# A hybrid encoder layer on one core: scores ahead of transposes in the attention, and the output projection in half columns between the last joins

**Profile.** One profiled execution on the slowest core, in us unless ns is written; L12 is line 12 of the kernel. 1 busy time (PEld: TensorE's weight loads), 2 busy tenths in 40 slices (PEclk: granted clock), 3 DMA queues, 4 the chain that ended last, 5 costly groups with the idle time before them and its releaser, 6 DMA issues.

```text
span 787.3 us, 12953 instructions
## 1 busy us (share of the span) xinstructions
PE 673.3 (86%) x5464; PEld 451.2 (57%) x5464; DVE 355.0 (45%) x618; ACT 193.7 (25%) x372; POOL 90.4 (11%) x122
## 2 busy tenths in 40 slices
PE   3999999899997768889878589999999999999700
PEld 2777776677775436788877234557445444444200
DVE  0407999346277344566665314544411211121158
ACT  0303110664452332223323502211101111111031
POOL 1000000000001004445450000000201101100050
PEclk9999999899998698999999689996899999999955
DMA  9212112111104000100063100019499999997473
GB/s 317 69 51 84 55 53 57 52 54 54 54 1 167 1 1 2 57 3 5 4 220 126 49 1 27 27 53 388 128 347 363 368 366 378 370 367 272 135 241 120
DMA packets 29654, 107.94 MB, mean 137 GB/s; under 512 B 8976, under 2 KB 12176, under 8 KB 25248
## 3 DMA queue, kind: packets, MB, share of 16 engines
q1 hardware_dynamic: 18136, 79.18, 28.7%
q10 hardware_dynamic: 7848, 14.86, 5.1%
q0 software_dynamic: 3616, 13.11, 4.6%
HBM read 92.49 MB, written 14.65 MB: 136 GB/s over the span
## 4 chain that ended last, share of the span: by engine, by line
PE 71%; DVE 19%; issue 3%; DMA 3%; ACT 2%; POOL 0%; DVEq 0%; POOLq 0%; SPq 0%; ACTq 0%
PE ps L1566 16%; PE ps L2132 14%; PE ps L1936 7%; PE ps L2142 7%; DVE r_unit L967 7%; PE ps L1786 2%; PE ps L1772 2%; DVE r_unit L983 2%; PE ps L2110 2%; DMA r_x<-in_xT 1%; PE ps L1907 1%; PE ps L1809 1%; PE ps L1956 1%; PE ps L1582 1%; PE ps L1622 1%
## 5 line engine op out<-in xcount | busy, mean ns | idle before, releaser
L1566 PE MATMUL ps<-r_x 128*128 128x288 f32 x800 | 201.6, 414 | 13.1 <-DMA r_x<-in_xT 13.1
L1566 PEld LDWEIGHTS ps<-r_x 128*128 128x128 f32 x800 | 154.8, 194 | 58.0 <-issue 14.6
L2132 PE MATMUL ps<-r_unit,mix 128*128 128x512 f32 x256 | 112.5, 592 | 0.0
L2132 PEld LDWEIGHTS ps<-r_unit,mix 128*128 128x128 f32 x256 | 47.4, 190 | 53.6 <-issue 53.6
L2142 PE MATMUL ps<-r_unit,mix 128*128 128x512 f32 x128 | 57.6, 593 | 0.9 <-DVE mix L1422 0.9
L1427 DVE TENSOR_TENSOR mix<-r_proj,ps 128x256 f32<-128x256 f32 x16 | 6.7, 420 | 104.6 <-ACT r_proj L885 104.6
L967 DVE SCALAR_TENSOR_TENSOR r_unit<-r_unit,par 128x606 f32<-128x606 f32 x60 | 51.0, 850 | 2.1
L566 POOL DMA_INDIRECT r_unit<-x_rows,block_tokens x16 | 16.0, 1002 | 256.5 <-PE ps L2110 128.2
L700 ACT COPY r_proj<-ps 128x288 f32<-128x288 f32 x25 | 10.0, 399 | 131.4 <-PE ps L1566 131.4
L2142 PEld LDWEIGHTS ps<-r_unit,mix 128*128 128x128 f32 x128 | 24.2, 190 | 31.3 <-issue 30.1
L1936 PE MATMUL ps<-r_gdn,mix 128*128 128x512 f32 x64 | 31.5, 629 | 8.0 <-DVE mix L1216 8.0
(11 more groups left out here) (367 smaller groups left out, 982.0 us busy)
## 6 DMA issues: line engine op xcount, KB each, us to landing
r_unit<-in_w_gu SPq DMA_DIRECT2D x16, 2048.0 KB, 9.7
r_unit<-in_w_dn SPq DMA_DIRECT2D x16, 1024.0 KB, 10.9
r_x<-in_w_in SPq DMA_DIRECT2D x25, 512.0 KB, 3.5
slots_y<-mix ACTq DMA_DIRECT2D x16, 512.0 KB, 9.5
r_x<-in_xT SPq DMA_DIRECT2D x2, 1152.0 KB, 13.2
r_gdn<-in_w_out SPq DMA_DIRECT2D x4, 512.0 KB, 5.6
r_proj<-in_x_tok SPq DMA_DIRECT2D x4, 512.0 KB, 5.2
r_proj<-in_w_out SPq DMA_DIRECT2D x4, 512.0 KB, 6.7
```

The costliest lines, as they stand in the source:

```text
L1566: last = mm(ps[:, 2 * (j % 2) + h, 0:HALF], wring[j % RING][:, k], xT[:, k, h * HALF:(h + 1) * HALF], start=(k == 0), stop=(k == KD - 1))
L2132: last = mm(ps[:, 2 + x], xbT[x][:, k], wgu[x][:, k], start=(k == 0), stop=(k == KD - 1))
```

**Timings so far.**

- median of 3 runs: 791.08 us (784.62, 791.08, 791.16)
- the profiled execution: 789.23 us, of which 787.3 us span from first to last instruction
- PE busy: 673.3 us (86% of the span)
- DVE, ACT, POOL busy: 355.0, 193.7, 90.4 us
- granted TensorE clock, mean: 0.922 of 2.4 GHz
- the chain that ended last: PE 71%, DVE 19%, issue 3%, DMA 3%, ACT 2%

**Reference program.**

```python
h = x @ w_in
oA = conv_module(...)            # columns 0-255 of mix
oB = gdn_mixer(...)              # 256-511: delta rule in chunks of 64, ends in
#   o * rsqrt(mean(o*o) + 1e-6) * norm_w * silu(z)          (per head of 64)
oC = rwkv_mixer(...)             # 512-767: RWKV-7, ends in
#   ((y-mean(y)) * rsqrt(var(y)+64e-5) * g + b + bonus) * gate (per head)
oD = fox attention               # 768-1023: s = q.k/8 + Fq - Fk, causal, softmax, @ v
mix = concat(oA, oB, oC, oD)
x1 = layer_norm(2**0.25 * x + mix @ w_out, ln1_g, ln1_b)
logits = x1 @ [router_g_w, router_e_w]    # 20 columns; then top-1 group, top-2 experts
x2 = layer_norm(2**0.25 * x1 + experts(x1), ln2_g, ln2_b)
```

**Change tried.** It is in four parts.

1. **Attention.** PE's loop becomes scores(w + 2), values(w - 1), transposes(w). The scores of a sample unit are cut in three parts that stand between other work. ACT's and DVE's orders follow: ACT does keys_first(w), exps(w + 2), output(w), and DVE takes the maximum of unit 8 after it has divided unit 7.
2. **Norms in four pieces** of 256, 128, 128 and 64 tokens. Pieces 0, 1 and 2 stand within the joins of tiles 3 and 4, each as soon as its tokens' outputs exist, and their two Ln share one step (`norm_scale`).
3. **Projection in half columns**, `project(i, q, part)`: tile i, columns q*512 on, in two parts of 4 matmuls, all of tiles 0 to 2 into bank 3. Parts stand between the steps of the last tile's joins. `residual(i, q)` empties a half, and the next half waits for it. Layer norm, transposes of x1 and logits move in between in the same way.
4. **Loads.** `w_out` blocks 5, 6 and 7 move to other places in SBUF and are loaded earlier; the input rows come after all of `w_out`, with a semaphore for each tile.

The core of the diff (the loops of joins for tiles 0 to 3 are as before but for the norm steps shown):

```diff
+        NORM_PIECES = [(0, 256), (256, 128), (384, 128), (TP, TS)]
+        PIECE_CHUNKS, PIECE_OF = (4, 6, 8, 9), (0, 0, 1, 2, 3)
+        HALVES_OUT = 2 * (NT - 1)
...
+            n = NORM_PIECES[x][1]
+            b, at = ((1, 3)[m], 0) if x == 0 else (1, m * 256)
+            return ps[:, b, at:at + 2 * n].rearrange("p (c t) -> p c t", c=2)
+        def last_join(i, m):
+            return (JOIN_E[m], 0) if i < NT - 1 else (JOIN_T[m], 256)
+        def out_half(i, q):
+            return ps[:, 3 if i < NT - 2 else 2 * q, :]
...
+            load_wout(7)
...
+            sp.wait_ge(S["j_arg"], NT)
+            sp.wait_ge(S["st_rows"], 16)
+            load_wout(5)
             sp.wait_ge(S["j_cp"], 2 * before(NT))
             sp.wait_ge(S["j_ct"], 2 * before(NT))
+            for k in (3, 4, 6):
+                load_wout(k)
+                sp.dma_start(xtok[0:n, i], a["x_tok"][t0:t0 + n]).then_inc(ld_xt[i], 16)
+                sp.dma_start(xtok[HALVES[q], NT - 1, 0:D // 2], a["x_tok"][TP:, q * (D // 2):(q + 1) * (D // 2)]).then_inc(ld_xt[NT - 1], 16)
...
+            def norm_scale(x):
+                n = NORM_PIECES[x][1]
+                act.wait_ge(S["n_var"], x + 1)
+                A(sq[:, 0, :, 0:n], norm_banks(x, 0), ACT.Ln, bias=RMS_EPS, scale=1.0 / HD)
+                o(A(sq[:, 1, :, 0:n], norm_banks(x, 1), ACT.Ln, bias=GN_EPS, scale=1.0 / HD))
+                A(sq[:, :, :, 0:n], sq[:, :, :, 0:n], ACT.Exp, scale=-0.5).then_inc(S["n_scale"], 1)
...
+            for w in range(LONG - 1):
+                keys_first(w)
+                exps(w + 2)
+                output(w)
+            keys_first(LONG - 1)
+            output(LONG - 1)
...
+            p = NT - 1
+            solved_copy(p - 1, 0)
+            solved_copy(p - 1, 1)
+            norm_squares(1)
+            for s in range(2):
+                inverse_copy(p, s, 0)
+                inverse_copy(p, s, 1)
+            norm_squares_c(1)
+            row_scale(0)
+            norm_scale(1)
+            for s in range(2, NJ - 1):
+                inverse_copy(p, s, 0)
+                inverse_copy(p, s, 1)
+            norm_squares(2)
+            row_scale(1)
+            norm_squares_c(2)
+            last_copy(p, 0)
+            last_copy(p, 1)
+            norm_scale(2)
+            solved_copy(p, 0)
+            solved_copy(p, 1)
+            norm_squares(3)
+            row_scale(2)
+            norm_squares_c(3)
+            x1_turned(0)
+            norm_scale(3)
+            x1_turned(1)
+            row_scale(3)
+            x1_turned(2)
+            row_scale(4)
+            x1_turned(3)
+            x1_turned(4)
...
+                ts, y, z = slice(t0, t0 + n), mixT[:, 2:4, t0:t0 + n], mixT[:, 4:6, t0:t0 + n]
+                dve.wait_ge(S["n_scale"], x + 1)
+                mark(TT(y, y, sq[:, 0, :, 0:n], ALU.mult))
+                mark(STT(z[:, 0], z[:, 0], pp("lnx_g", 0), sq[:, 1, 0, 0:n], ALU.mult, ALU.mult))
+                o(STT(z[:, 1], z[:, 1], pp("lnx_g", 1), sq[:, 1, 1, 0:n], ALU.mult, ALU.mult))
+                mark(STT(y, y, pp("gnorm"), gzs[:, :, ts], ALU.mult, ALU.mult))
+                mark(STT(z[:, 0], z[:, 0], pp("lnx_b", 0), bonus[:, 0, ts], ALU.add, ALU.add))
+                o(STT(z[:, 1], z[:, 1], pp("lnx_b", 1), bonus[:, 1, ts], ALU.add, ALU.add))
+                o(TT(z, z, gate[:, :, ts], ALU.mult), S["n_done"])
+            def residual(i, q):
+                x = xtok[:, i, q * 512:(q + 1) * 512]
+                dve.wait_ge(S["o_y"], 2 * i + q + 1)
+                dve.wait_ge(ld_xt[i], 16)
+                o(STT(x, x, ALPHA, out_half(i, q), ALU.mult, ALU.add), S["o_x"])
...
+                if s == NJ - 1 and i == NT - 2:
+                    pe.wait_ge(S["n_scale"], 1)
...
+            def project(i, q, part):
+                t0 = TILES[i][0]
+                pe.wait_ge(S[("ld_wa", "ld_wb")[part]], 64)
+                if part == 0:
+                    pe.wait_ge(S["n_done"], PIECE_OF[i] + 1)
+                    if 0 < 2 * i + q < HALVES_OUT - 2:
+                        pe.wait_ge(S["o_x"], 2 * i + q)
+                for x, k in enumerate(WOUT_PARTS[part]):
+                    last = mm(out_half(i, q), mixT[:, k, t0:t0 + P], wout[k][:, q * 512:(q + 1) * 512],
+                              start=(part == x == 0), stop=(part == 1 and x == 3), skip_group_check=True)
+                if part:
+                    last.then_inc(S["o_y"], 1)
+            def project_last():
+                pe.wait_ge(S["n_done"], PIECE_OF[NT - 1] + 1)
+                pe.wait_ge(S["o_x"], HALVES_OUT - 2)
+                for part, ks in enumerate(WOUT_PARTS):
+                    for x, k in enumerate(ks):
                         for q in range(2):
+                            last = mm(ps[HALVES[q], 3, :], mixT[:, k, TP:], wout[k][:, q * 512:(q + 1) * 512],
+                                      start=(part == x == 0), stop=(part == 1 and x == 3), skip_group_check=True)
                 last.then_inc(S["o_y"], 1)
...
             for w in range(LONG - 2):
+                scores(w + 2)
+                if w:
+                    values(w - 1)
                 transposes(w)
-                scores(w + 2)
-                values(w)
             pe.wait_ge(S["ld_cache"], 32)
+            sample_scores(LONG, 0)
+            sample_scores(LONG, 1)
+            values(LONG - 3)
             transposes(LONG - 2)
-            sample_scores(LONG)
+            sample_scores(LONG, 2)
+            sample_scores(LONG + 1, 0)
             values(LONG - 2)
             transposes(LONG - 1)
+            sample_scores(LONG + 1, 1)
+            values(LONG - 1)
+            sample_scores(LONG + 1, 2)
...
+            p, e = NT - 1, NT - 2
+            join_middle(p, 0, 0)
+            join_middle(p, 0, 1)
+            solves(e)
+            project(0, 0, 0)
+            join_sum(p, 0, 0)
+            join_sum(p, 0, 1)
+            stack(e, 0)
+            project(0, 0, 1)
+            join_middle(p, 1, 0)
+            join_middle(p, 1, 1)
+            norm_sums(1)
+            project(0, 1, 0)
+            join_sum(p, 1, 0)
+            join_sum(p, 1, 1)
+            project(0, 1, 1)
+            join_middle(p, 2, 0)
+            join_middle(p, 2, 1)
+            stack(e, 1)
+            norm_variance(1)
+            project(1, 0, 0)
+            join_sum(p, 2, 0)
+            join_sum(p, 2, 1)
+            project(1, 0, 1)
+            join_middle(p, 3, 0)
+            join_middle(p, 3, 1)
+            project(1, 1, 0)
+            join_sum(p, 3, 0)
+            join_sum(p, 3, 1)
+            state_and_output(2 * e)
+            project(1, 1, 1)
+            join_middle(p, 4, 0)
+            join_middle(p, 4, 1)
+            state_and_output(2 * e + 1)
+            project(2, 0, 0)
+            norm_sums(2)
+            join_sum(p, 4, 0)
+            join_sum(p, 4, 1)
+            project(2, 0, 1)
+            norm_variance(2)
+            solves(p)
+            project(2, 1, 0)
+            stack(p, 0)
+            stack(p, 1)
+            project(2, 1, 1)
+            state_and_output(2 * p)
+            project(3, 0, 0)
+            norm_sums(3)
+            project(3, 0, 1)
+            x1_transposes(0)
+            norm_variance(3)
+            project(3, 1, 0)
+            logits(0)
+            x1_transposes(1)
+            project(3, 1, 1)
+            logits(1)
+            x1_transposes(2)
+            project_last()
+            logits(2)
+            x1_transposes(3)
+            logits(3)
+            x1_transposes(4)
+            logits(4)
```

More of the change, by code:

```diff
@@ L1299, in _ @@
-            dve.wait_ge(S["o_y"], NT)
-            dve.wait_ge(S["ld_lnh"], 64)
-            x = xtok[:, NT - 1, 0:D // 2]
-            o(STT(x, x, ALPHA, ps[:, 0, :], ALU.mult, ALU.add), S["o_x"])
-            layer_norm_halves(x)
+            negative_max(0)
+            negative_max(1)
+            for w in range(LONG - 2):
+                normalise(w)
+                negative_max(w + 2)
+            normalise(LONG - 2)
+            normalise(LONG - 1)
+            negative_max(LONG)
+            normalise(LONG)
@@ new lines, in _ @@
+            p, e = NT - 1, NT - 2
+            for m in range(2):
+                join_middle(p, 0, m)
+            for m in range(2):
+                inverse_turned(p, 0, m)
+            stacked(e, 0)
+            residual(0, 0)
+            for m in range(2):
+                join_middle(p, 1, m)
+            norm_centre(1)
+            for m in range(2):
+                inverse_turned(p, 1, m)
+            residual(0, 1)
+            for m in range(2):
+                join_middle(p, 2, m)
@@ new lines, in _ @@
+            row_sums(0)
+            stacked(e, 1)
+            for m in range(2):
+                inverse_turned(p, 2, m)
+            rows_done(0)
+            residual(1, 0)
+            for m in range(2):
+                join_middle(p, 3, m)
+            norm_mixers(1)
+            for m in range(2):
```

(27 more changed lines are left out.)

448 lines of the change are left out of this document (175 added, 273 removed).

**Estimate beforehand.** PE was taken as the bound, busy 86% of the span, so gains come from its waits and lower clock. 789.2 - 17 (attention) - 19 (norms and projection) = 753.2, given as 754 for the median; range 743 to 772.

**Effect.** The edit saved 5.6% of the run time.

The change ran in 745.29 us (median of 4 runs, 743.96 to 746.75) beside 790.57 us for the kernel before on the same chip (4 runs, 784.62 to 791.16). The ratio is 0.944, 95% interval 0.939 to 0.949. A second series on another chip gave 748.35 against 789.39, ratio 0.949 [0.945, 0.952]. The forecast was 754, with 743 to 772 as its range.

The account below looks back on a forecast made before the run.

Parts of the forecast that it names:

- Attention: Attention loop and sample part: new orders save 14.4 us in the loop and 2.5 in the sample part, together 17.
- the two small passes: Attention loop: the two small units take 3.0 us each, limited by DVE and ACT.
- The clock's part: Attention loop: some 7 of the 14.4 us saved come from PE's clock returning from 0.72 to 1.0.
- Rival 1: Attention: the clock stays low, so the gain there is 8 to 10 us, about 762 in all; chance 0.10.
- Norms and projection: Joins to last logits: 128 us become 102.3 of work plus 6 of new waits, less 0.7 for hand-overs; 19 saved.
- project(1, 1, 0): Projection half: its residual queues behind rows_done(0) on DVE, so PE waits 1.3 us for bank 3.
- Piece 0's table steps: Tile 3: norm_scale's 4.8 us on ACT, queued ahead of level 3's copies, exposes 1 us.
- norm_mixers(0): Tile 3: about 4 us of DVE delays the first projection part by about 0.5 us.
- norm_scale(2): Late in tile 4: ACT does it ahead of the solve's copies; all but 1 us is covered.
- Tail: After project_last: other work fills DVE's time for the last rows; two waits for ACT's copy of x1 cost 2 us.
- Table loads: norm_scale on ACT: the skill page's drain of about 1380 ns per switch, up to 8.3 us more, was not counted.
- Rivals 2 and 3: Norm steps lengthen tiles 3 and 4, about 766, chance 0.12; DVE's queue delays projection halves, 812 at worst, chance 0.04.

Follow-up runs that it names:

- e3: Kernel before plus one unread 512-column matmul ahead of the transposes of units 1 to 5; 779.33 us against 785.14, ratio 0.990.
- e5: Changed kernel with two more unused DVE reductions over the half ahead of each of the eight residuals; 751.15 us beside 748.35 for the change.
- e11: Changed kernel with a one-column square root between the two Ln of pieces 1 to 3, two more table loads each; 751.81 us against 790.26 before, ratio 0.954.
- e12: Changed kernel with norm_scale's Ln, Ln and Exp replaced by two ACT square roots and a DVE reciprocal; 753.75 us against 790.26 before, ratio 0.957.
- e7: Changed kernel with a one-column square root between the two Ln of all four pieces, two more table loads each; 756.40 us beside 748.35 for the change.

**Why the prediction was right, and where it was not.**

The direction, the mechanism and the range held: 745.3 in 743 to 772, 9 us below the point. Step by step:

- **Attention, 17 forecast, 23.9 measured.** This is the term that was mis-sized. The loop of six passes takes 15.7 us (253.60 to 269.27) where I worked out 20.4, and before it was 34.8: 19.1 saved, not 14.4. Of the 4.7 us, half are the two small passes: I had DVE and ACT as their limit at 3.0 each, 6.0 together, and they took 3.65 (253.60 to 257.25), with one chain of DVE (1.9 us, 254.78 to 256.67) that PE covers but for 0.27. The two middle passes, 3.1 each forecast, took 2.51 and 2.67. The two long ones, 4.1 each, took 3.31 and 3.53. There my 4.0 us for 512 keys came from scaling rows of 384 keys by columns (0.95 + 2.1 + 1.0). These rows were good, at a clock of 1.00 (267.13 to 270), but the scaling was not: transposes, scores and values of 512 keys take 0.81 + 1.92 + 0.81. The sample part saved 4.1 instead of 2.5, and 0.6 came ahead of the loop.
- **The clock's part, 7 forecast:** e3 shows 6.3 net, with the order of before. Rival 1 (the clock stays low) is refuted by 1.00 in the window.
- **Norms and projection, 19 forecast, 19.7 measured** (17.5 in the second profile), of which 17.4 are the change's, as shown above. From tile 4's first join to the last logits, the stretch of the sum, it takes 109.6 us in both profiles, against the forecast's 102.3 + 6 = 108.3. PE is idle 3.5 us of them, not 6. The terms are less right than their sum, and one is missing: PE's last logits run at 0.67 (8.90 us busy of 10.70), which is 2.9 us above the same work at full clock. I had counted that work at full clock and allowed only for waits. That the sum came out is in part luck. project(1, 1, 0): 1.3 forecast, 0 measured, with 0.2 us of slack (e5, e11). Piece 0's table steps: 1 us forecast; e12 without its reciprocal puts it at 0.4. norm_mixers(0): 0.5 forecast, 0.9 measured. norm_scale(2): 1 forecast, nothing visible, with some 2 us of slack (e11). Tail: waits of 2 forecast, 1.8 measured, without the clock's 2.9.
- **Table loads:** no drain, as the trace of before had it.
- **Rivals 2 and 3** (norm steps stall the joins; DVE's queue sets the pace of halves) did not come true, but e5, e7 and e11 show how near they are: 2.8 us more of ACT in tile 3 comes through in full, and so does nearly all of the 3 us by which DVE ends one residual later in e5.
- **Loads, 0 forecast:** PE has no wait for a load from 366 to 497.
- **From the logits to the end, 250 forecast, 247.8 measured.** The 1.8 us are within the spread of that stretch.

**What to carry to other kernels.**

Before a stretch is sized by the limit of a side engine, list that engine's steps and what the main engine does beside them: here two passes put at 3.0 us each "by DVE and ACT" took 3.65 together, half of what the forecast of the loop missed. Scaling a row by columns overshoots where the time doesn't grow in proportion: four transposes took 0.59 us and six took 0.81, where I had scaled to 0.95. Count the clock of the stretch that is left, too, and not only its waits. When filler work is put between the steps of a dependent chain, look for the one place whose slack is smallest, because extra time on a side engine costs nothing up to that slack and its full length beyond it; a mean per step says nothing. Before two instructions are traded for another on another engine, have a row for the new one at its real size.

**What the runs showed of the hardware.**

- DVE's reciprocal over 128 x 1024 fp32 took 6.5 to 6.6 us, and four of them over 1024, 512, 512 and 256 elements 14.9 us together, 6.3 to 6.8 ns per element of a partition; a subtraction and multiplication of the same size took 1.28 (L1267). The Trainium skill, ScalarE: Activation LUTs, What it computes, recommends VectorE's reciprocal followed by a square root on ACT in place of the Rsqrt function. In this kernel the pair, in the other order, lost against two Ln and an Exp with two table loads, 1.28 + 1.28 + 1.06 + 0.60 + 0.49 = 4.7 us on ACT.
- Adding five matmuls (e3) shortened the attention by 6.3 us; the granted clock from 250 to 286 us rose from 0.72 to 0.95.
- The same instructions of the first joins ran at 0.83, 0.91 or 1.00 in different profiles, and a gap without a shown releaser took 0.37 or 2.56 us at 1.00; together they moved the first column of the table by 5 us. Differences below some 3 us had to be read from stretches of the traces.
- Behind a wait of 2.4 to 2.5 us at one and the same step the clock stood at 0.50 for 3.5 us in e5 and e7, and stayed at 1.00 in e11.
- In the last logits the clock was 0.50 from behind a wait of 1.1 us to the end of the logits. The weight loads there (PEld) were busy all through a tile's logits, and 16 records of 20 columns took 1.89 us at 1.00 and 3.60 at 0.50.
